# Down projection of an encoder step: one level of Strassen, seven quarter products for a pair of output tiles

## Chip, cores and metric

The kernel runs on one core of one Trainium2 chip. The metric is the device time of one execution in microseconds; lower is better.

## The reference, cut to what matters

One step of a hybrid encoder for 512 prompt rows and 64 sample rows (576 tokens, `TOK`), with `D_MODEL` 1024 and `D_FF` 4096, all in float32. The change touches only the last part of it:

```python
def merge_ffn(x, oa, ob, gates, w_proj_a, w_proj_b, w_out, g_norm2, w_up, w_down):
    ...
    x = x + merged @ w_out
    u = jnp.square(jax.nn.relu(rmsnorm(x, g_norm2) @ w_up))
    return x + u @ w_down
...
    y_prompt = rmsnorm(xp, g_final)
    y_sample = rmsnorm(xs, g_final)
```

## The kernel before

Activations are kept transposed: features on the 128 partitions, 576 tokens along the free axis, in tiles of 128 features. `xT` holds the eight tiles of the residual stream. Float32 products are made of three passes of the faster format: each operand is split into a rounded high part and the rest (`w_hi`, `w_lo`; `a_hi`, `a_lo`; `h_hi`, `h_lo`), and high x high, high x low and low x high are added up in PSUM.

The unit of work is a panel (L1092): one output tile of 128 features. It runs over eight k-tiles; for each, three passes on two halves of 288 tokens (`HALF`), six matmuls of 128x288, so 48 matmuls, into the two banks of one of two buffers of `pan`. A weight panel comes in four slots of `w_hi` and `w_lo`. Four engines feed it: SyncE (SP) loads 256 columns of a weight, two panels, into one of two `raw` buffers (L358 to L363); ScalarE rounds a panel of 128x1024 into `w_hi` (L425) as soon as the panel whose slot it takes has been computed; GpSimd subtracts (`w_lo`, L376); and SP may reload `raw` once GpSimd is through.

The MLP goes in four rounds `c`. Each has eight up panels (1024 of the 4096 hidden features) and eight down panels that add this round's share to `xT`. After an up panel VectorE multiplies by the norm factors (`up_t`, L1034), makes the squared ReLU (`up_f`, L1036), ScalarE rounds it into `a_hi` (L672), VectorE subtracts into `a_lo` (L1039). After a down panel VectorE adds the two banks to `xT` (L1048). In the last round the down panels are taken by L1067, and squares for the final norm (L690, L1070) and transposes of finished tiles (L1429, taken by L1061 and L1063) are put between the panels; then follow the sums of squares (L1401), the mean (L1024), the scaling and the stores.

Each engine runs its own queue in order, written out by hand; semaphores join them. An operation that waits holds up all that stands behind it on its engine. `tile_out` tells that a panel is computed, `tile_taken` that its banks are free, `u_ready` that a hidden tile is split.

## Time and profile before

| what | us |
|---|---|
| three runs | 915.56, 916.02, 917.99 (median 916.02) |
| profiled execution, its own time | 917.14 |
| its span, first to last instruction | 915.0 |
| mean granted TensorE clock, share of full speed | 0.978 |
| PE busy | 867.7 |
| VectorE (DVE), ScalarE (ACT), GpSimd (POOL) busy | 485.1, 339.1, 330.6 |

The profile is one execution taken by the hardware profiler. PE is the matmul side of TensorE, PEld its weight loads. A row of a timeline gives the start within the span, the duration in microseconds, the engine, the line, the operation and its tiles (out<-in), and, in brackets, how long the engine had been idle and what ended that. Matmuls overlap one another, so their recorded durations are longer than the distance from one to the next. The granted clock is 1.00 at 2.4 GHz and 0.50 at 1.2 GHz.

### The profile page before, as it was taken

Reading aid. Unit: us, or ns where it says so; the run is one execution under the profiler, and the core shown is the slowest. Engines: PE = TensorE matmul, PEld = TensorE weight load, DVE = VectorE, ACT = ScalarE, POOL = GpSimd, SP = SyncE. Lnnn points to the kernel's source line nnn. Section 1 sums busy time; section 2 is a strip of 40 time slices with the busy share of each in tenths; the row PEclk is TensorE's granted clock in tenths of the full one; section 3 lists DMA queues with packets and bytes.
Section 4 is the critical chain, followed back from the end, with each engine's and each line's share of the span. In section 5 each row is a group of like instructions: output and inputs, shape, how many; then the busy total and the mean of one; then the engine's idle time right before and its main releaser. Section 6 shows DMA issues by size and latency. Waiting matters only on the chain.

```text
span 915.0 us, 16047 instructions
## 1 busy us (share of the span) xinstructions
PE 867.7 (95%) x6389; PEld 847.7 (93%) x6389; DVE 485.1 (53%) x803; ACT 339.1 (37%) x568; POOL 330.6 (36%) x150
## 2 busy tenths in 40 slices
PE   6987999999899797999999999999999999999994
PEld 4987999999898797999999999999999999999994
DVE  5557888435687868679435551045213541055543
ACT  4342676243457474863333221122212221132311
POOL 2441222322542737333433343444434343343410
PEclk9997999999999898999999999999999999999998
DMA  6741111523111111124322222122222222122102
GB/s 208 252 149 56 48 47 48 190 83 120 47 48 46 46 46 46 46 71 172 115 73 67 92 93 81 59 92 92 92 68 70 92 92 92 53 84 92 47 1 103
DMA packets 67386, 78.10 MB, mean 85 GB/s; under 512 B 2520, under 2 KB 62992, under 8 KB 66960
## 3 DMA queue, kind: packets, MB, share of 16 engines
q1 hardware_dynamic: 67200, 77.45, 26.0%
q8 instruction: 29, 0.48, 0.2%
q10 hardware_dynamic: 144, 0.07, 0.0%
q14 instruction: 13, 0.11, 0.0%
HBM read 70.15 MB, written 8.93 MB: 86 GB/s over the span
## 4 chain that ended last, share of the span: by engine, by line
PE 80%; DVE 10%; ACT 3%; issue 1%; ACTq 0%; DVEq 0%
PE pan L1088 71%; PE att L1266 5%; DVE sp L932 2%; PE att L1205 1%; DVE sp_lo L938 1%; DVE sp_hi L936 1%; DVE ob_lo L988 1%; PE att L1178 1%; DVE negm L835 1%; PE att L1195 1%; DVE sp L927 1%; DVE qkvT L765 1%; PE att L1344 1%; ACT s_sw L497 0%; PE att L1429 0%
## 5 line engine op out<-in xcount | busy, mean ns | idle before, releaser
L376 POOL TENSOR_TENSOR w_lo<-raw,w_hi 128x1024 fp32r<-128x1024 f32 x114 | 285.2, 2504 | 542.2 <-ACT w_hi L425 401.9
L1088 PE MATMUL pan<-a_hi,w_hi 128*128 128x288 f32 x1184 | 259.0, 301 | 1.6 <-DVE qkvT L765 1.6
L1088 PE MATMUL pan<-a_lo,w_hi 128*128 128x288 f32 x1184 | 256.5, 299 | 0.0
L1088 PE MATMUL pan<-a_hi,w_lo 128*128 128x288 f32 x1184 | 256.2, 298 | 0.0
L425 ACT ACTIVATE w_hi<-raw 128x1024 fp32r<-128x1024 f32 x92 | 97.1, 1059 | 282.0 <-PE pan L1088 281.8
L1088 PEld LDWEIGHTS pan<-a_hi,w_hi 128*128 128x128 f32 x1184 | 193.0, 192 | 3.5 <-issue 3.1
L1088 PEld LDWEIGHTS pan<-a_lo,w_hi 128*128 128x128 f32 x1184 | 193.6, 192 | 0.0
L1088 PEld LDWEIGHTS pan<-a_hi,w_lo 128*128 128x128 f32 x1184 | 193.5, 191 | 0.0
L1088 PE MATMUL pan<-h_hi,w_hi 128*128 128x288 f32 x512 | 109.9, 296 | 0.0
L1088 PE MATMUL pan<-h_hi,w_lo 128*128 128x288 f32 x512 | 109.7, 295 | 0.0
L1088 PE MATMUL pan<-h_lo,w_hi 128*128 128x288 f32 x512 | 109.6, 295 | 0.0
L1048 DVE TENSOR_TENSOR xT<-pan,xT 128x576 f32 x24 | 18.2, 758 | 124.5 <-PE pan L1088 124.5
L1088 PEld LDWEIGHTS pan<-h_hi,w_hi 128*128 128x128 f32 x512 | 82.6, 188 | 0.1
L1088 PEld LDWEIGHTS pan<-h_hi,w_lo 128*128 128x128 f32 x512 | 82.7, 188 | 0.0
L1088 PEld LDWEIGHTS pan<-h_lo,w_hi 128*128 128x128 f32 x512 | 82.6, 188 | 0.0
L1039 DVE TENSOR_TENSOR a_lo<-up_f,a_hi 128x576 f32 (+1 forms) x32 | 57.2, 1787 | 30.5 <-ACT a_hi L672 30.5
L1034 DVE TENSOR_TENSOR up_t<-pan,rms 128x576 f32<-128x576 f32 x32 | 24.2, 757 | 68.3 <-PE pan L1088 68.2
L672 ACT ACTIVATE a_hi<-up_f 128x576 f32 (+1 forms) x32 | 22.0, 688 | 33.7 <-DVE up_f L1036 33.7
L432 ACT ACTIVATE w_hi<-raw 128x1024 fp32r<-128x1024 f32 x18 | 18.7, 1051 | 38.2 <-PE pan L1088 38.2
L932 DVE TENSOR_TENSOR sp<-sp 128x256 f32<-128x256 f32 (+1 forms) x32 | 28.8, 899 | 1.1
L1036 DVE SCALAR_TENSOR_TENSOR up_f<-up_t 128x576 f32<-128x576 f32 x32 | 28.7, 896 | 1.1
L1266 PE MATMUL att<-sp_hi,suffix 128*128 128x256 f32 (+2 forms) x42 | 14.4, 353 | 15.1 <-DVE sp_lo L938 15.1
(204 smaller groups left out, 1089.0 us busy)
## 6 DMA issues: line engine op xcount, KB each, us to landing
raw<-in_w_in SPq DMA_DIRECT2D x34, 512.0 KB, 4.9
raw<-in_w_up SPq DMA_DIRECT2D x32, 512.0 KB, 4.6
raw<-in_w_down SPq DMA_DIRECT2D x32, 512.0 KB, 4.3
raw<-in_w_out SPq DMA_DIRECT2D x8, 512.0 KB, 4.0
x_spill<-xT SPq DMA_DIRECT2D x1, 2304.0 KB, 9.6
xT<-x_spill SPq DMA_DIRECT2D x1, 2304.0 KB, 11.7
x_rows<-in_x_prompt SPq DMA_DIRECT2D x2, 1024.0 KB, 7.3
raw<-in_w_pa SPq DMA_DIRECT2D x4, 512.0 KB, 4.1
```

Source lines behind the costliest of these rows:

```text
L376: nc.gpsimd.tensor_tensor(w_lo[:, slot, :, :], raw[:, rs, :, j * P:(j + 1) * P], w_hi[:, slot, :, :].bitcast(F32), ALU.subtract).then_inc( ...
L425: nc.scalar.activation(w_hi[:, slot4(j), :, :], raw[:, 1 - j // 2, :, (j % 2) * P:(j % 2 + 1) * P], ACT.Copy).then_inc(w_hi_ready, 1)
L432: nc.scalar.activation(w_hi[:, n % 4, :, :], raw[:, n // 2 % 2, :, (n % 2) * P:(n % 2 + 1) * P], ACT.Copy).then_inc(w_hi_ready, 1)
L672: nc.scalar.activation(a_hi[:, i * 4 + j, :], up_f[:, j % 2, :], ACT.Copy).then_inc(u_hi_ready, 1)
L765: nc.vector.scalar_tensor_tensor(out=halves(qkvT[:, tile, :]), in0=pan_out(buf), scalar=qscale_of(tile), in1=halves(rms[:]), op0=ALU.mult, ...
L932: nc.vector.tensor_tensor(sp[:, to:to + w], sp[:, to:to + w], sp[:, late:late + w], ALU.add).then_inc(sp_added, 1)
L1034: nc.vector.tensor_tensor(halves(up_t[:, j % 2, :]), pan_out(j % 2), halves(rms[:]), ALU.mult).then_inc(tile_taken, 2)
L1036: nc.vector.scalar_tensor_tensor(out=up_f[:, j % 2, :], in0=up_t[:, j % 2, :], scalar=0.0, in1=up_t[:, j % 2, :], op0=ALU.max, op1=ALU.mul ...
L1039: nc.vector.tensor_tensor(a_lo[:, i * 4 + j, :], up_f[:, j % 2, :], a_hi[:, i * 4 + j, :].bitcast(F32), ALU.subtract).then_inc(u_ready, 1)
L1048: nc.vector.tensor_tensor(halves(xT[:, i * 4 + j, :]), pan_out(j % 2), halves(xT[:, i * 4 + j, :]), ALU.add).then_inc(tile_taken, 2)
L1088: got = nc.tensor.matmul(out[:, h, 0:HALF], w, x[:, h * HALF:(h + 1) * HALF], start=first and n == 0, stop=last and n == 2)
L1266: return nc.tensor.matmul(out, lhsT, rhs, start=start, stop=stop, skip_group_check=True)
```

## The change

The down projection of a round is a product of a 1024 x 1024 part of `w_down` with 1024 x 576 activations. For a pair `p` of output tiles, the weights are cut into four quarters (output tile 0 or 1, and k-half 0 or 1), the activations into four (k-half, token half). Strassen's scheme in Winograd's form gets the pair from seven products of quarters, P1 to P7, instead of eight. Each product is 4 k-tiles x 3 passes of 128x288 matmuls into one bank.

- The hidden units are kept as seven forms `F_hi`, `F_lo` in place of `a_hi`, `a_lo`: three plain quarters, and four sums and differences made by VectorE in `T_f`. One k-half consists of the even tiles, the other of the odd ones.
- The weights need four sums S1 to S4 (`S_f`), made by VectorE from `raw` (sum_1 to sum_4). ScalarE rounds plain quarters and sums (`pair_high`), GpSimd makes the low parts of the plain quarters (`pair_lo`), VectorE those of the sums (low_13, low_2, low_4).
- The products are added to `xT` one by one by VectorE (`take`). Bank A of a pair takes P1, then P6 and P7 on top of each other; bank C takes P5, then P3; two banks of `att` take P2 and P4. PE's order is P1, P2, P4, P6, P5, P7, P3. In pair 0 of a round, P2, P4, P6 and P5 first run over three of their four k-tiles and then finish.
- The up panels keep their form. The squares, transposes and adds of the last round are placed between the products; the last two tiles are transposed in the order 7, 6.
- SP's loads of `w_down` wait for the new semaphores, with the same bytes, and GpSimd's splits of the up panels stand in the same queue ahead of its lows for the pairs.

The diff, cut:

```diff
+        F_hi = at("F_hi", [P, 7, 4, HALF], F32R, aoff)
+        F_lo = work("F_lo", [P, 7, 4, HALF], 36864, F32R)
...
+        T_f = work("T_f", [P, 4, HALF], 78336)
+        S_f = work("S_f", [P, 4, 4, P], 82944)
...
+                    sp_.dma_start(raw[:, 1 - p % 2, 4 * h:4 * h + 4, :], w_down.rearrange("(c j two p) n -> c two p j n", two=2, j=4, p=P)
+                                  [c, h, :, :, p * 256:(p + 1) * 256]).then_inc(raw_in[1 - p % 2], 16)
...
+            def downs(c):
+                for p in range(4):
+                    if p < 2:
+                        sp_.wait_ge(w_lo_ready, up_panel(c, 5 + 2 * p) + 1)
+                    else:
+                        sp_.wait_ge(pair_lo, c * 8 + (2 * (p - 2) + 2))
+                        sp_.wait_ge(sum_ready, c * 16 + (4 * (p - 2) + 4))
+                    load_down(c, p)
...
+            for c in range(3):
+                downs(c)
+                for i in range(4):
+                    if i < 2:
+                        sp_.wait_ge(pair_lo, c * 8 + (2 * (i + 2) + 2))
+                        sp_.wait_ge(sum_ready, c * 16 + (4 * (i + 2) + 4))
+                    else:
+                        sp_.wait_ge(w_lo_ready, up_panel(c + 1, 2 * i - 3) + 1)
+                    load_up(c + 1, i)
+            downs(3)
...
-            with pool.Fori(9, BODIES) as b:
+            with pool.Fori(9, 12) as b:
...
+            with pool.Fori(0, 4) as c:
+                for n in range(8):
+                    split(slot4(n % 4), 1 - n // 2 % 2, n % 2, up_panel(c, n) + 1)
+                for p in range(4):
+                    rs = 1 - p % 2
+                    pool.wait_ge(d_hi, c * 20 + (5 * p + 1))
+                    nc.gpsimd.tensor_tensor(w_lo[:, 2, :, :], raw[:, rs, :, 0:P], w_hi[:, 2, :, :].bitcast(F32), ALU.subtract).then_inc(pair_lo, 1)
+                    pool.wait_ge(d_hi, c * 20 + (5 * p + 2))
+                    nc.gpsimd.tensor_tensor(w_lo[:, 3, 0:4, :], raw[:, rs, 4:8, P:2 * P], w_hi[:, 3, 0:4, :].bitcast(F32), ALU.subtract).then_inc(pair_lo, 1)
...
+            def pair_high(c, p, step):
+                rs = 1 - p % 2
+                if step == 0:
+                    act.wait_ge(raw_in[rs], down_raw(c, p))
+                    nc.scalar.activation(w_hi[:, 2, :, :], raw[:, rs, :, 0:P], ACT.Copy).then_inc(d_hi, 1)
+                elif step == 1:
+                    nc.scalar.activation(w_hi[:, 3, 0:4, :], raw[:, rs, 4:8, P:2 * P], ACT.Copy).then_inc(d_hi, 1)
+                    act.wait_ge(sum_ready, c * 16 + (4 * p + 2))
+                    nc.scalar.activation(w_hi[:, 3, 4:8, :], S_f[:, S_OF["S2"], :, :], ACT.Copy).then_inc(d_hi, 1)
+                elif step == 2:
+                    act.wait_ge(sum_ready, c * 16 + (4 * p + 3))
+                    nc.scalar.activation(w_hi[:, 0, :, :], S_f[:, 0:2, :, :].rearrange("p s j n -> p (s j) n"), ACT.Copy).then_inc(d_hi, 1)
+                else:
+                    act.wait_ge(sum_ready, c * 16 + (4 * p + 4))
+                    nc.scalar.activation(w_hi[:, 1, 0:4, :], S_f[:, S_OF["S4"], :, :], ACT.Copy).then_inc(d_hi, 1)
...
+            def up_tile(c, n, norm=False):
+                j = n // 2
+                act.wait_ge(tile_out, 2 * up_panel(c, n) + 2)
+                if n < 4:
+                    round_up(c, n + 4)
+                else:
+                    pair_high(c, 0, n - 4)
+                if norm:
+                    root(2)
+                act.wait_ge(uf_ready, c * 8 + (n + 1))
+                if n % 2 == 0:
+                    nc.scalar.activation(F_hi[:, 0, j, :], up_f[:, 0, 0:HALF], ACT.Copy).then_inc(u_hi_ready, 1)
+                else:
+                    nc.scalar.activation(F_hi[:, 1:3, j, :], halves(up_f[:, 1, :]), ACT.Copy).then_inc(u_hi_ready, 1)
+                    act.wait_ge(t_ready, c * 4 + (j + 1))
+                    nc.scalar.activation(F_hi[:, 3:7, j, :], T_f[:], ACT.Copy).then_inc(t_hi_ready, 1)
+            def down_pair(c, p):
+                for step, done in enumerate((2, 4, 6, 7)):
+                    act.wait_ge(prod_out, c * 28 + (7 * p + done))
+                    if p < 3:
+                        pair_high(c, p + 1, step)
+                    else:
+                        round_up(c + 1, step)
...
+            for p in range(3):
+                if p:
+                    for b in range(2):
+                        square(b, 2 * p - 2 + b, slice(0, TOK), 7 * (12 + p), 11 + 2 * p - 4 + b + 1 if p > 1 else None)
+                down_pair(3, p)
+            for b in range(2):
+                square(b, 4 + b, slice(0, TOK), 7 * 15, 14 + b)
+            square(0, 6, slice(0, HALF), 7 * 15 + 2, 16)
+            square(1, 7, slice(0, TOK), 7 * 15 + 6, 17)
+            square(0, 6, slice(HALF, TOK), 7 * 15 + 7, None)
...
+            def up_tile(c, n):
+                j, b, number = n // 2, n % 2, up_panel(c, n)
+                dve.wait_ge(tile_out, 2 * number + 2)
+                nc.vector.tensor_tensor(halves(up_t[:, b, :]), pan_out(b), halves(rms[:]), ALU.mult).then_inc(tile_taken, 2)
+                dve.wait_ge(tile_taken, 2 * number + 2)
+                nc.vector.scalar_tensor_tensor(out=up_f[:, b, :], in0=up_t[:, b, :], scalar=0.0, in1=up_t[:, b, :],
+                                               op0=ALU.max, op1=ALU.mult).then_inc(uf_ready, 1)
+                dve.wait_ge(uf_ready, c * 8 + (n + 1))
+                low, high = slice(0, HALF), slice(HALF, TOK)
+                if b == 0:
+                    nc.vector.tensor_tensor(T_f[:, 0, :], up_f[:, 0, high], up_f[:, 0, low], ALU.subtract).then_inc(t_part, 1)
+                    dve.wait_ge(u_hi_ready, c * 8 + (n + 1))
+                    nc.vector.tensor_tensor(F_lo[:, 0, j, :], up_f[:, 0, low], F_hi[:, 0, j, :].bitcast(F32), ALU.subtract).then_inc(forms_ready, 1)
+                else:
+                    dve.wait_ge(t_part, c * 8 + (2 * j + 1))
+                    nc.vector.tensor_tensor(T_f[:, 1, :], up_f[:, 1, high], T_f[:, 0, :], ALU.subtract).then_inc(t_part, 1)
+                    nc.vector.tensor_tensor(T_f[:, 2, :], up_f[:, 1, high], up_f[:, 0, high], ALU.subtract)
+                    dve.wait_ge(t_part, c * 8 + (2 * j + 2))
+                    nc.vector.tensor_tensor(T_f[:, 3, :], T_f[:, 1, :], up_f[:, 1, low], ALU.subtract).then_inc(t_ready, 1)
+                    dve.wait_ge(u_hi_ready, c * 8 + (n + 1))
...
+                    dve.wait_ge(t_hi_ready, c * 4 + (j + 1))
+                    nc.vector.tensor_tensor(F_lo[:, 3:7, j, :], T_f[:], F_hi[:, 3:7, j, :].bitcast(F32), ALU.subtract).then_inc(forms_ready, 1)
...
+            def sum_1(c, p):
+                dve.wait_ge(raw_in[1 - p % 2], down_raw(c, p))
+                if p or not isinstance(c, int) or c:
+                    dve.wait_ge(s_lo, c * 12 + 3 * p)
+                nc.vector.tensor_tensor(S_f[:, S_OF["S1"], :, :], quarter(p, 1, 0), quarter(p, 1, 1), ALU.add).then_inc(sum_ready, 1)
+            def sum_2(c, p):
+                dve.wait_ge(sum_ready, c * 16 + (4 * p + 1))
+                nc.vector.tensor_tensor(S_f[:, S_OF["S2"], :, :], S_f[:, S_OF["S1"], :, :], quarter(p, 0, 0), ALU.subtract).then_inc(sum_ready, 1)
...
+            def sum_4(c, p):
+                dve.wait_ge(sum_ready, c * 16 + (4 * p + 2))
+                nc.vector.tensor_tensor(S_f[:, S_OF["S4"], :, :], quarter(p, 0, 1), S_f[:, S_OF["S2"], :, :], ALU.subtract).then_inc(sum_ready, 1)
+            def low_2(c, p):
+                dve.wait_ge(d_hi, c * 20 + (5 * p + 3))
+                nc.vector.tensor_tensor(w_lo[:, 3, 4:8, :], S_f[:, S_OF["S2"], :, :], w_hi[:, 3, 4:8, :].bitcast(F32), ALU.subtract).then_inc(s_lo, 1)
+            def low_13(c, p):
+                dve.wait_ge(d_hi, c * 20 + (5 * p + 4))
+                nc.vector.tensor_tensor(w_lo[:, 0, :, :], S_f[:, 0:2, :, :].rearrange("p s j n -> p (s j) n"), w_hi[:, 0, :, :].bitcast(F32),
+                                        ALU.subtract).then_inc(s_lo, 1)
+            def low_4(c, p):
+                dve.wait_ge(d_hi, c * 20 + (5 * p + 5))
+                nc.vector.tensor_tensor(w_lo[:, 1, 0:4, :], S_f[:, S_OF["S4"], :, :], w_hi[:, 1, 0:4, :].bitcast(F32), ALU.subtract).then_inc(s_lo, 1)
+            def up_phase(c):
+                for n in range(8):
+                    up_tile(c, n)
+                    if n == 4:
+                        sum_1(c, 0)
+                        sum_2(c, 0)
+                        sum_3(c, 0)
+                        sum_4(c, 0)
+                    elif n == 5:
+                        low_2(c, 0)
+                    elif n == 6:
+                        low_13(c, 0)
...
+            def take(c, p, product, tile, cols, bank, op=ALU.add, before=0):
+                dve.wait_ge(prod_out, c * 28 + (7 * p + product))
+                if before:
+                    dve.wait_ge(taken, c * 28 + (TAKEN0 + 7 * p + before))
+                nc.vector.tensor_tensor(xT[:, tile, cols], xT[:, tile, cols], bank, op).then_inc(taken, 1)
+            def down_pair(c, p, rows_1=None, rows_2=None, adds=None):
+                low, high = slice(0, HALF), slice(HALF, TOK)
+                bank_a, bank_c = pan[:, p % 2, 0, 0:HALF], pan[:, p % 2, 1, 0:HALF]
+                if p:
+                    low_13(c, p)
+                low_4(c, p)
+                if p < 3:
+                    sum_1(c, p + 1)
+                take(c, p, 1, 2 * p, low, bank_a)
+                if p < 3:
+                    sum_2(c, p + 1)
+                take(c, p, 2, 2 * p, low, att[:, 1, 0:HALF], before=1)
+                if p < 3:
+                    sum_3(c, p + 1)
+                if adds:
+                    adds()
+                take(c, p, 3, 2 * p + 1, low, att[:, 0, 0:HALF], op=ALU.subtract)
+                if p < 3:
+                    sum_4(c, p + 1)
+                if rows_1:
+                    rows_1()
+                take(c, p, 4, 2 * p, high, bank_a)
+                take(c, p, 5, 2 * p + 1, high, bank_c)
+                if p < 3:
+                    low_2(c, p + 1)
+                if rows_2:
+                    rows_2()
+                dve.wait_ge(prod_out, c * 28 + (7 * p + 6))
+                dve.wait_ge(taken, c * 28 + (TAKEN0 + 7 * p + 5))
+                nc.vector.tensor_tensor(halves(xT[:, 2 * p + 1, :]), halves(xT[:, 2 * p + 1, :]), bank_a.unsqueeze(1).to_broadcast([P, 2, HALF]),
+                                        ALU.add).then_inc(taken, 1)
+                take(c, p, 7, 2 * p, high, bank_c, before=4)
+            up_phase(0)
...
+                add_squares(2 * p, 0)
+                add_squares(2 * p + 1, 1)
+            down_pair(3, 0)
+            for p in range(1, 4):
+                down_pair(3, p, rows_1=lambda: take_rows(2 * p - 2), rows_2=lambda: take_rows(2 * p - 1), adds=lambda: add_pair(p - 1))
+            add_squares(6, 0, slice(0, HALF))
+            add_squares(7, 1)
+            add_squares(8, 0, slice(HALF, TOK))
+            take_rows(KT - 2)
             take_rows(KT - 1)
             mean(2)
...
+            def product(out, slot, half, form, part=(0, 4), fresh=True):
+                for j in range(*part):
+                    k = 4 * half + j
+                    acc(out, w_hi[:, slot, k, :], F_hi[:, form, j, :], start=fresh and j == 0)
+                    acc(out, w_hi[:, slot, k, :], F_lo[:, form, j, :])
+                    got = acc(out, w_lo[:, slot, k, :], F_hi[:, form, j, :], stop=j == 3)
+                return got
...
+            def down_pair(c, p, rows_1=None, rows_2=None):
...
+                bank_a, bank_c = pan[:, p % 2, 0, 0:HALF], pan[:, p % 2, 1, 0:HALF]
+                if p < 2:
+                    pe.wait_ge(tile_taken, 2 * up_panel(c, 6 + p) + 2)
+                was_taken(-8)
+                pe.wait_ge(pair_lo, c * 8 + (2 * p + 1))
+                if p == 0:
+                    for j in range(4):
+                        forms(3 * j + 1)
+                        got = product(bank_a, 2, 0, 0, (j, j + 1))
+                    got.then_inc(prod_out, 1)
+                    was_taken(-5)
+                    p2((0, 3))
+                    was_taken(-4)
+                    pe.wait_ge(pair_lo, c * 8 + (2 * p + 2))
+                    p4((0, 3))
+                    was_taken(1)
+                    pe.wait_ge(s_lo, c * 12 + (3 * p + 1))
+                    p6((0, 3))
+                    pe.wait_ge(s_lo, c * 12 + (3 * p + 2))
+                    p5((0, 3))
+                    forms(11)
+                    p2((3, 4)).then_inc(prod_out, 1)
+                    forms(12)
+                    p4((3, 4)).then_inc(prod_out, 1)
+                    p6((3, 4)).then_inc(prod_out, 1)
+                    p5((3, 4)).then_inc(prod_out, 1)
+                else:
+                    product(bank_a, 2, 0, 0).then_inc(prod_out, 1)
+                    was_taken(-5)
+                    p2().then_inc(prod_out, 1)
+                    was_taken(-4)
+                    pe.wait_ge(pair_lo, c * 8 + (2 * p + 2))
+                    p4().then_inc(prod_out, 1)
+                    if rows_1:
+                        rows_1()
+                    was_taken(1)
+                    pe.wait_ge(s_lo, c * 12 + (3 * p + 1))
+                    p6().then_inc(prod_out, 1)
+                    was_taken(-7)
+                    pe.wait_ge(s_lo, c * 12 + (3 * p + 2))
+                    p5().then_inc(prod_out, 1)
+                    if rows_2:
+                        rows_2()
+                was_taken(4)
+                product(bank_a, 0, 1, 5, fresh=False).then_inc(prod_out, 1)
+                was_taken(5)
+                pe.wait_ge(s_lo, c * 12 + (3 * p + 3))
+                product(bank_c, 1, 0, 2, fresh=False).then_inc(prod_out, 1)
...
+                    if n < 2:
+                        pe.wait_ge(taken, c * 28 + (TAKEN0 + 7 * (n + 3)))
+                    panel(up_panel(c + 1, n), slot4(n % 4), n % 2, h_hi, h_lo)
+            def x_rows_out(n, taken_by):
+                rows, last = ROW_BANKS[n == KT - 1]
+                pe.wait_ge(taken, TAKEN0 + taken_by)
+                if 0 < n < KT - 1:
+                    pe.wait_ge(xo_ready, n)
                 for t in range(TT + 1):
-                    w, b0 = width(t), 2 * (n % 2)
-                    out = att[:, b0, t * P:(t + 1) * P] if t < TT else att[0:NEW, b0 + 1, 0:P]
-                    got = nc.tensor.transpose(out, xT[:, n, t * P:t * P + w], ident[:])
+                    out = rows[:, t * P:(t + 1) * P] if t < TT else last
+                    got = nc.tensor.transpose(out, xT[:, OUT_ORDER[n], t * P:t * P + width(t)], ident[:])
                 got.then_inc(xo_out, 1)
```

## Rows read from the trace of the kernel before

**Rows 1.** Page, first part: busy time, share of the span and instructions.
```profile
PE 867.7 (95%) x6389; PEld 847.7 (93%) x6389; DVE 485.1 (53%) x803; ACT 339.1 (37%) x568; POOL 330.6 (36%) x150
```
**Rows 2.** Busy time by stretch, columns PE, PEld, DVE, ACT, POOL, clock, DMA.
```profile
538.47:589.67 51.20, 51.20 (x387) 51.20 (x386) 8.94 (x10) 9.17 (x9) 19.41 (x8) 1.00 0.26 82
...
844.87:899.90 55.03, 55.03 (x422) 55.03 (x420) 26.20 (x30) 11.62 (x14) 12.31 (x5) 1.00 0.06 20
```
**Rows 3.** Timeline behind the end of an up panel, at 596.07.
```profile
596.07 0.43 PE L1088 MATMUL pan<-h_hi,w_hi 128*128 128x288 f32 x2
596.27 1.06 ACT L425 ACTIVATE w_hi<-raw 128x1024 fp32r<-128x1024 f32 x1 [5.34 <-PE pan L1088]
...
596.34 0.76 DVE L1034 TENSOR_TENSOR up_t<-pan,rms 128x576 f32<-128x576 f32 x1 [5.59 <-PE pan L1088]
...
597.41 2.73 POOL L376 TENSOR_TENSOR w_lo<-raw,w_hi 128x1024 fp32r<-128x1024 f32 x1 [4.01 <-ACT w_hi L425]
...
598.01 0.69 ACT L672 ACTIVATE a_hi<-up_f 128x576 f32 x1 [0.68 <-DVE up_f L1036]
...
598.85 1.90 DVE L1039 TENSOR_TENSOR a_lo<-up_f,a_hi 128x576 f32 x1 [0.96 <-ACT a_hi L672]
```
**Rows 4.** Timeline, a GpSimd and a VectorE operation that start together.
```profile
533.47 2.38 POOL L376 TENSOR_TENSOR w_lo<-raw,w_hi 128x1024 fp32r<-128x1024 f32 x1 [3.73 <-ACT w_hi L425]
533.50 2.97 DVE L1036 SCALAR_TENSOR_TENSOR up_f<-up_t 128x576 f32<-128x576 f32 x1
```
**Rows 5.** Timeline in the attention stage, VectorE and GpSimd.
```profile
265.16 0.68 DVE L985 TENSOR_TENSOR sp<-att,ob_hi 64x512 f32<-64x512 f32 x1 [1.64 <-ACT ob_hi L636]
265.26 1.29 POOL L391 TENSOR_TENSOR q_lo<-qkvT,q_hi 64x512 fp32r<-64x512 f32 x1
...
265.96 1.13 DVE L988 TENSOR_TENSOR ob_lo<-sp,ob_lo 64x512 f32 x1
266.60 1.64 POOL L392 TENSOR_TENSOR k_st<-qkvT,k_st 64x512 fp32r<-64x512 f32 x1
```
**Rows 6.** Timeline of VectorE, two operations in a row.
```profile
258.72 0.69 DVE L974 TENSOR_TENSOR v_st<-vR,v_st 128x512 fp32r<-128x512 f32 x1
...
259.32 0.68 DVE L978 TENSOR_TENSOR sp_lo<-sp,sp_hi 128x512 fp32r<-128x512 f32 x1
```
**Rows 7.** VectorE by line and form: count, busy us, mean ns.
```profile
L777 DVE TENSOR_TENSOR qa_st<-qkvT,qa_st 64x2304 fp32r<-64x2304 f32 x2 | 5.1, 2554 | 1.1 <-ACT qa_st L481 1.1
```
**Rows 8.** Timeline of PE, matmuls into one bank of `att`.
```profile
256.08 0.28 PE L1266 MATMUL att<-sp_hi,suffix 128*128 128x256 f32 x1
256.20 0.28 PE L1266 MATMUL att<-sp_lo,suffix 128*128 128x256 f32 x1
```
**Rows 9.** Timeline of the last round: transposes between panels, and the mean.
```profile
893.10 0.71 PE L1429 MATMUL att<-ident,xT 128*128 128x128 f32 x5
...
900.03 0.71 PE L1429 MATMUL att<-ident,xT 128*128 128x128 f32 x5
...
904.77 0.16 DVE L1024 TENSOR_SCALAR ss<-att 128x4 f32<-128x4 f32 x1 [0.62 <-PE att L1401]
```
**Rows 10.** Busy time by stretch, as rows 2: two stretches at a lower clock.
```profile
86.72:90.12 3.40, 3.40 (x18) 3.38 (x16) 1.49 (x8) 1.88 (x8) 0.00 (x0) 0.50 0.00 0
...
359.80:366.50 6.70, 5.52 (x23) 5.14 (x22) 5.66 (x10) 1.58 (x3) 0.85 (x1) 0.50 0.00 0
```
**Rows 11.** Timeline of PE in the first of them, twelve matmuls from 86.98 on.
```profile
86.98 0.68 PE L1088 MATMUL pan<-a_hi,w_hi 128*128 128x288 f32 x2
...
89.86 0.31 PE L1205 MATMUL att<-pT_hi,va_st 128*64 128x128 f32 x1
```
**Rows 12.** Whom PE waited for: us in total, times, longest us.
```profile
PE att L1266 <- DVE sp_lo L938: 15.1, 7, 3.7
...
PE att L1195 <- ACT s_sw L507: 2.4, 1, 2.4
```
**Rows 13.** Page, DMA issues: count, KB each, us to landing.
```profile
raw<-in_w_down SPq DMA_DIRECT2D x32, 512.0 KB, 4.3
```

172 lines of the change are left out of this document (86 added, 86 removed).

## The prediction

> **What bounds the kernel now.** I read the page's first part, then its costliest groups, then the busy time of single stages. TensorE is busy for 95% of the span [rows 1], nearly all of it the 128x288 matmuls of L1088. In the MLP it never rests: one round of the down projection (eight panels) takes 51.20 us with PE at 51.20, VectorE at 8.94, GpSimd at 19.41, clock 1.00 [rows 2]. A panel is 48 matmuls, so one costs 51.20/384 = 0.1333 us. Only matmuls set the time, and each matmul removed is 0.1333 us, as long as the other engines keep up. Whether they do is read from their rows, next.
>
> **The gain.** A pair of output tiles takes seven products of 4x3 matmuls, 84, in place of 96: 12 x 0.1333 = 1.6 us less, 11.2 instead of 12.8. Sixteen pairs: 25.6 us. Twelve matmuls in a row now go to one bank. The nearest rows are matmuls of 256 columns into one bank, 0.12 us apart [rows 8], so I take 0.1333 for 288; the bank costs nothing.
>
> **Prices of the new work.** VectorE: 512 elements with two SBUF inputs show 0.69 us and leave the engine 0.60 us later [rows 6]; 2304 elements take 2.55 us and 576 take 0.76, a slope of 1.04 ns per element [rows 3, 7]. So the spacing of two operations is 0.37 us for 288, 0.60 for 512, 1.14 for 1024, 1.27 for 1152, and 0.10 more where the second needs the first's result. ScalarE: 1.06 for 1024, 0.69 for 576 [rows 3], so about 0.63 for 512 and 1.17 for 1152 (estimates from these two). From the boundary of two products, ScalarE starts after 0.20 us, VectorE after 0.27, and GpSimd 1.14 after ScalarE's start [rows 3]. GpSimd: 2.39 for 1024, 1.29 for 512 [rows 4, 5].
>
> **The lock.** VectorE's up_f, started 0.03 us after a GpSimd operation of 2.38 us, took 2.97 in place of 0.76, ending 0.62 after GpSimd did [rows 4]. a_lo, at 598.85, ended 0.61 after GpSimd [rows 3]. At 266.55 the waiting VectorE operation went first and the next GpSimd one was stretched from 1.29 to 1.64 [rows 5]. So the one that starts first blocks the other to its end, and the one already waiting goes next. An operation that reads PSUM (265.16) isn't blocked [rows 5]. The takes (PSUM + xT) are therefore free of it, but the sums S1 to S4, the lows, T and F_lo all read SBUF twice. The Trainium skill (SBUF — State Buffer, "SBUF: two separate sides") calls the shared port pair an exclusive lock in which the loser fully blocks. By that rule, the trace agrees; were it a split of bandwidth, a sum would take about twice its 0.60 us instead of up to 3 us, and the result would be that of the no-lock rival below.
>
> **Pairs 1 and 2 of a round** (zero is the boundary to P1; PE nominally starts P2 at 1.6, P4 3.2, P6 4.8, P5 6.4, P7 8.0, P3 9.6). VectorE: take 7 of the pair before at 0.27, low_13 0.64, low_4 1.78, sum_1 2.50, take 1 3.10, sum_2 3.47, take 2 4.07, sum_3 4.44. GpSimd's first low is ready at 3.2 + 0.20 + 1.14 = 4.54. Sum_3 thus starts 0.10 us ahead; GpSimd runs from 5.1 to 7.5; take 3 lies beside it; sum_4 is blocked until 7.5 and ends at 8.05; take 4 ends at 8.45. P7 accumulates in take 4's bank and waits for it: PE loses 0.5 us. Pair: 11.7. (If GpSimd wins the 0.10 us race: it runs 4.54 to 6.93, sum_3 ends at 7.5, GpSimd's second low 7.5 to 8.8, sum_4 9.35, take 4 9.75: PE loses 1.8, pair 13.0.)
>
> **Pair 3** has no sums and no GpSimd operation ahead of take 4: 11.2.
>
> **Pair 0** (zero is the end of up panel 7). PE runs P1 for 1.6 and three quarters of P2 and of P4, to 4.0, then must see take 1 before P6 enters the same bank. But take 1 is queued on VectorE behind all of up tile 7: up_t 0.27, up_f 1.06, T 1.85 to 3.05, F_lo of 576 2.97, ScalarE's T_hi 3.1 to 4.3, F_lo of 1152 4.4, low_4 5.68, sum_1 6.40, take 1 7.0 to 7.46. PE waits 4.0 to 7.5: 3.5 us. Then P6, P5 and the last quarters; P2 is out at 10.3, P5 at 11.5. Take 2 10.6, sum_3 10.98, take 3 11.58, sum_4 asked at 11.96; GpSimd asks at 10.3 + 0.29 + 1.06 + 0.09 = 11.74 and holds the lock until 14.13, so sum_4 ends at 14.7 and take 4 at 15.1. P7 wanted to start at 11.5: 3.6 us. Pair 0: 11.2 + 3.5 + 3.6 = 18.3.
>
> **Rounds 0 to 2:** 18.3 + 2 x 11.7 + 11.2 = 52.9 against 51.2 [rows 2], +1.7 each, +5.2.
>
> **Round 3** holds transposes of the output too: a panel there is 900.03 - 893.10 = 6.93 us, 0.53 of it transposes [rows 9], and the stretch from panel 7's end to the last panel's is 55.0 [rows 2]. New: pair 0 18.3. In pairs 1 and 2 VectorE has two adds of squares (0.76 each, lockable) and take_rows (0.9) between sum_3 and take 4; with both GpSimd lows between them take_rows ends at 11.8 and take 4 at 12.2, while PE has finished P5 at 8.5 and its next transpose waits for take_rows: 3.3 us. Each 15.6. Pair 3 12.3. Sum 61.8: +6.8. The tail from the last matmul to the mean was 904.77 - 900.03 = 4.7 [rows 9]; half a tile of squares and P3's shorter take save about 0.8.
>
> **Up panels.** Per two tiles VectorE has 7.5 us of work, plus up to 2 x 2.4 behind GpSimd's splits: 12.3 of 12.8. It runs 1.6 us late after odd tiles, about 3 late at tile 5 where the sums of pair 0 lie, and is on time at tile 7. PE needs a tile two panels on, 6.4 us of cover, so I cost this at nothing; without the cover it is 1 to 2 us a round. SP now issues loads behind pair_lo and sum_ready; a load lands in 4.3 us [rows 13], and the tightest (up load 2, issued 10 us into pair 3, wanted 6.6 into the next round) has 2 to 3 us spare. Three jumps to the head of a longer loop: nothing to 1 us each.
>
> **The clock.** After PE's waits of 2.4 us (for s_sw) and 3.7 us (for sp_lo) [rows 12] the granted clock was 0.50 (1.2 GHz) for 3.4 to 6.8 us [rows 10]; 12 matmuls then took 89.86 - 86.98 = 2.88 us in place of 1.60 [rows 11]. 3.4 us of it cost 3.4 x 0.444 = 1.5. There will be ten waits of 3.3 to 3.6 us (two in each pair 0, one each in pairs 1 and 2 of round 3): +15 if each lowers the clock once, between 0 and 30. The 1.8 us waits are below any that did so here.
>
> **Sum.** +5.2 + 6.8 - 0.8 + 15 = +26.2 on the profiled execution's 917.1 (span 915.0): 943.3. That execution lies 1.1 above the median of the runs, so 942.2.
>
> **Rivals.**
> - GpSimd wins the race in pairs 1 and 2 of rounds 0 to 2: 6 x 1.3 = 7.8 more, 950. It decides on 0.10 us; a register wait more on VectorE does it.
> - The clock stays high, or falls for few of the waits: 916 + 11 to 19, 927 to 935.
> - No lock for these operations: pair 0 loses 3.5 and 1.5 (16.2), pairs 1 to 3 take 11.2, a round 49.8; -4.2 for three rounds, -1.9 and -0.8 at the end, plus 0 to 6 for four waits: 909 to 915. Against it stand rows 3 to 5.
> - The other side: all new work is hidden and the 25.6 us and 0.8 of the tail come in: 889.6. This is so if take 1 is done within 4.0 us of up panel 7 (and take 4 within 8.0 of a pair's start). VectorE's least chain up to take 1 is 7 us, so it needs the order in its queue to be other than I read.
> - VectorE falls behind in the up panels as well, or clock and lock lengthen one another: over 955.
>
> **How the numbers follow.** Forecast as summed, 0.41; race lost 0.23; high clock 0.18; no lock 0.08; full gain 0.03; beyond 955 0.07. The likeliest is 942. The range 926 to 955 holds the first three, 0.82. Faster by over 0.3% (about what a measurement can tell here, 2.7 us) is the full gain and most of no lock: 0.10; within 0.3% 0.04; slower 0.86.
>
> **What would show it.** PE busy per down round about 45 us in a longer stretch; PE waiting for VectorE's take 1 (3.5 us) and take 4 (3.6) once per round each; sum_4 at 2 to 3 us mean instead of 0.69; S sums of pair 1 with GpSimd's 128x1024 ahead of them; clock 0.50 stretches after the waits; VectorE busy for over 100 us more than before. I am wrong if pair 0 lasts under 14 us, if sum_4 shows 0.69, or if the up panels are not 6.4 us apart.

## The result, and the profile after

The changed kernel takes 946.36 us (944.48 to 950.34), the kernel before 916.84 beside it: ratio 1.0333, 95% interval 1.0309 to 1.0356. It is 29.5 us slower. The forecast was 942, slower, in a range of 926 to 955.

The page's first part, where [rows 1] stood before; and from the groups by line, VectorE's four sums of weights S4, S1, S2, S3, in that order (count | busy us, mean ns):

```profile
PE 860.4 (91%) x6197; PEld 836.4 (89%) x6197; DVE 650.4 (69%) x1076; ACT 382.2 (41%) x633; POOL 316.4 (34%) x150
```
```profile
L1192 DVE TENSOR_TENSOR S_f<-raw,S_f 128x512 f32<-128x512 f32 x16 | 30.1, 1880 | 0.0
L1178 DVE TENSOR_TENSOR S_f<-raw 128x512 f32<-128x512 f32 x16 | 11.0, 690 | 0.6
L1183 DVE TENSOR_TENSOR S_f<-S_f,raw 128x512 f32<-128x512 f32 x16 | 11.0, 686 | 0.1
L1187 DVE TENSOR_TENSOR S_f<-raw 128x512 f32<-128x512 f32 x16 | 11.0, 685 | 0.0
```

192 matmuls are gone, VectorE is busy for 165.3 us more (time in which it stands blocked counts as busy), and the span is 942.4. Three of the sums cost the 0.69 us that the form costs anywhere; sum_4 costs 1.88 in the mean. Next the busy time by stretch, columns as in [rows 2]: pairs 0 to 3 of the first down round, the up panels behind it, and the last down round.

```profile
538.56:559.69 21.13, 14.52 (x87) 14.05 (x86) 13.47 (x19) 5.65 (x7) 4.03 (x2) 0.84 0.13 40
559.69:571.35 11.66, 11.44 (x87) 11.21 (x86) 10.07 (x14) 3.92 (x5) 4.55 (x2) 1.00 0.15 45
571.35:583.03 11.68, 11.46 (x87) 11.23 (x86) 10.08 (x14) 3.92 (x5) 4.47 (x2) 1.00 0.28 87
583.03:594.23 11.20, 11.20 (x87) 11.20 (x86) 5.13 (x9) 3.82 (x4) 4.98 (x3) 1.00 0.21 73
...
594.21:645.41 51.20, 51.20 (x386) 51.20 (x385) 37.95 (x44) 15.96 (x19) 19.27 (x8) 1.00 0.33 103
...
859.93:928.33 68.40, 55.31 (x370) 54.40 (x369) 50.12 (x75) 19.99 (x27) 12.26 (x6) 0.88 0.05 16
```

The reader sees the whole case here. Pair 3, 11.20 us, has the promised gain. The up panels take 51.20 us although VectorE is busy for 38 of them. Pair 0 takes 21.13 us with TensorE busy for 14.5, at clock 0.84. The four down rounds take 55.65, 54.38, 57.74 and, to the last product, 68.3 us; before they took 51.2 three times and 54.4. That is 14.2 + 13.9 us more. The tail behind the last product is 0.8 shorter, and 915.0 + 28.1 - 0.8 = 942.3 is the span.

The timeline of pair 0 shows both waits, and the waits by partner show their sum over the kernel (us in total, times, longest):

```profile
544.12 0.68 DVE L1208 TENSOR_TENSOR w_lo<-S_f,w_hi 128x512 fp32r<-128x512 f32 x1
544.84 0.69 DVE L1178 TENSOR_TENSOR S_f<-raw 128x512 f32<-128x512 f32 x1
545.45 0.45 DVE L1229 TENSOR_TENSOR xT<-xT,pan 128x288 f32<-128x288 f32 x1
...
545.95 0.61 PE L1496 MATMUL pan<-F_hi,w_hi 128*128 128x288 f32 x1 [3.24 <-DVE xT L1229]
...
551.55 2.34 POOL L478 TENSOR_TENSOR w_lo<-raw,w_hi 128x1024 fp32r<-128x1024 f32 x1 [23.18 <-ACT w_hi L739]
...
551.75 2.69 DVE L1192 TENSOR_TENSOR S_f<-raw,S_f 128x512 f32<-128x512 f32 x1
554.36 0.81 DVE L1229 TENSOR_TENSOR xT<-xT,pan 128x288 f32<-128x288 f32 x2
...
554.86 0.40 PE L1496 MATMUL pan<-F_hi,w_hi 128*128 128x288 f32 x1 [3.38 <-DVE xT L1229]
```
```profile
PE pan L1496 <- DVE xT L1229: 28.6, 14, 3.9
...
PE att L1744 <- DVE x_out L1283: 5.9, 2, 3.0
```

P6 waits for take 1 (L1229 at 545.45), which stands behind VectorE's work on up tile 7, low_4 and sum_1. P7 waits for take 4, which stands behind sum_4, and sum_4 waits for GpSimd's 2.34 us low. In pairs 1 and 2 it is the close race that was forecast:

```profile
564.12 0.68 DVE L1187 TENSOR_TENSOR S_f<-raw 128x512 f32<-128x512 f32 x1
564.73 0.45 DVE L1229 TENSOR_TENSOR xT<-xT,att 128x288 f32<-128x288 f32 x1
565.09 2.53 DVE L1192 TENSOR_TENSOR S_f<-raw,S_f 128x512 f32<-128x512 f32 x1
```
```profile
564.20 2.87 POOL L478 TENSOR_TENSOR w_lo<-raw,w_hi 128x1024 fp32r<-128x1024 f32 x1 [8.63 <-ACT w_hi L739]
```

Sum_3 asks 0.08 us ahead of GpSimd and keeps its 0.68; GpSimd grows from 2.34 to 2.87; sum_4 is blocked. The last part of the loss is the clock, in two stretches of the columns of [rows 2]:

```profile
545.41:548.82 3.41, 2.87 (x12) 2.87 (x13) 1.09 (x3) 0.00 (x0) 0.00 (x0) 0.50 0.00 0
757.03:763.86 6.83, 5.48 (x23) 5.48 (x24) 1.87 (x4) 0.00 (x0) 0.00 (x0) 0.50 0.00 0
```

There are eight such stretches in the MLP, four of 3.41 us and four of 6.83, 41.0 us in all. Each begins late in one of the ten waits of 2.96 to 3.87 us or soon behind it; the waits that begin at 649.56 and 892.23 have none. 6.0 of the 41.0 us lie within the waits themselves, where a slow clock costs nothing. In the other 35.0 the clock costs what the prediction read from the kernel before, and the first of the two rows shows it again: twelve matmuls in 2.87 us in place of 1.60. That is 35.0 x 0.444 = 15.5 us.

### The profile page after: what moved, and what is told of

It reads as the page before. It is cut to its first block, busy times and chain, and to the rows that moved or that the text cites. A ratio compares the mean times of both kernels' runs of the same rounds, so it can differ in the third digit from the quotient of the medians.

```text
span 942.4 us, 16010 instructions
## 1 busy us (share of the span) xinstructions
PE 860.4 (91%) x6197; PEld 836.4 (89%) x6197; DVE 650.4 (69%) x1076; ACT 382.2 (41%) x633; POOL 316.4 (34%) x150
## 4 chain that ended last, share of the span: by engine, by line
PE 70%; DVE 17%; ACT 4%; issue 4%; DVEq 0%; ACTq 0%
PE pan L1318 47%; PE pan L1496 11%; PE att L1496 7%; DVE S_f L1192 2%; DVE sp L1046 2%; DVE xT L1229 2%; PE att L1435 1%; DVE sq_sum L1289 1%; DVE sp_lo L1052 1%; DVE sp_hi L1050 1%; DVE ob_lo L1102 1%; PE att L1408 1%; DVE negm L949 1%; PE att L1425 1%; DVE sp L1041 1%
## 5 line engine op out<-in xcount | busy, mean ns | idle before, releaser
L1318 PE MATMUL pan<-a_hi,w_hi 128*128 128x288 f32 x672 | 148.5, 303 | 1.9 <-DVE qkvT L879 1.9
L1318 PE MATMUL pan<-a_lo,w_hi 128*128 128x288 f32 x672 | 146.3, 300 | 0.0
L1318 PE MATMUL pan<-a_hi,w_lo 128*128 128x288 f32 x672 | 146.0, 299 | 0.0
L1496 PE MATMUL pan<-F_hi,w_hi 128*128 128x288 f32 x320 | 103.7, 324 | 28.6 <-DVE xT L1229 28.6
L1318 PEld LDWEIGHTS pan<-a_hi,w_hi 128*128 128x128 f32 x672 | 110.5, 194 | 3.7 <-issue 3.4
L1318 PEld LDWEIGHTS pan<-a_hi,w_lo 128*128 128x128 f32 x672 | 110.8, 193 | 0.0
L1318 PEld LDWEIGHTS pan<-a_lo,w_hi 128*128 128x128 f32 x672 | 110.6, 193 | 0.0
L1496 PE MATMUL pan<-F_lo,w_hi 128*128 128x288 f32 x320 | 100.8, 315 | 0.0
L1496 PE MATMUL pan<-F_hi,w_lo 128*128 128x288 f32 x320 | 100.5, 314 | 0.0
L732 ACT ACTIVATE w_hi<-raw 128x1024 fp32r<-128x1024 f32 x28 | 29.7, 1062 | 61.4 <-PE pan L1318 39.5
```

The lines of the kernel that those rows point to most:

```text
L732: nc.scalar.activation(w_hi[:, slot4(n % 4), :, :], raw[:, 1 - n // 2 % 2, :, (n % 2) * P:(n % 2 + 1) * P], ACT.Copy).then_inc(w_hi_ready, 1)
L1318: got = nc.tensor.matmul(out[:, h, 0:HALF], w, x[:, h * HALF:(h + 1) * HALF], start=first and n == 0, stop=last and n == 2)
L1496: return nc.tensor.matmul(out, lhsT, rhs, start=start, stop=stop, skip_group_check=True)
```

## The experiments

Each kernel is the changed one with the edit shown, unless told otherwise. The sum of the prediction has four terms to be tested: the place of take 1, the place of sum_4 behind the lock, the clock, and the race between sum_3 and GpSimd. Then comes what is left when all are gone. The rival explanation throughout is that VectorE's mere load (69% busy) is what costs, in which case no order of its queue could win.

**Take 1 earlier.** It goes into up tile 7, between the two F_lo operations, where P1's end is near.

```diff
+                    if n == 7:
+                        take(c, 0, 1, 0, slice(0, HALF), pan[:, 0, 0, 0:HALF])
                     dve.wait_ge(t_hi_ready, c * 4 + (j + 1))
...
-                take(c, p, 1, 2 * p, low, bank_a)
+                if p:
+                    take(c, p, 1, 2 * p, low, bank_a)
```

> Only the place of pair 0's take 1 in VectorE's queue changes: it goes into up tile 7, behind the first F_lo and ahead of F_lo of 1152, low_4 and sum_1. My theory (PE waits for takes that are queued behind other VectorE work): the 3.2 us wait ahead of P6 in pair 0 falls to 0.2 or less, the wait ahead of P7 stays at 3.3 to 3.7 us, four waits of 3.2 us and some of the low clock behind them go: 926 to 932. Rival (VectorE has simply too much work per pair, so the wait ahead of P7 takes over what the first one loses): 943 to 948.

Measured: 925.74 us (ratio 1.0115, 1.0085 to 1.0146). Timeline of VectorE and PE in its pair 0:

```profile
541.72 0.45 DVE L1231 TENSOR_TENSOR xT<-xT,pan 128x288 f32<-128x288 f32 x1
...
547.04 2.47 DVE L1194 TENSOR_TENSOR S_f<-raw,S_f 128x512 f32<-128x512 f32 x1
```
```profile
549.93 0.40 PE L1499 MATMUL pan<-F_hi,w_hi 128*128 128x288 f32 x1 [3.46 <-DVE xT L1231]
```

P6's wait is gone, and P7's stands at 3.46. The rounds fell to 50.97, 51.20, 51.19 and 64.0 us, and the low clock from 41.0 to 20.5 us; the time is 0.3 us under the expected range. The wait was a matter of order, not of load: no work was taken away.

In the last round the rival is right in part: P7's wait there grew from 3.29 to 4.96 us. A memset of `sq_sum` (0.54 us) stands ahead of low_4 in that round, VectorE is later, and sum_3 comes 0.25 us behind GpSimd (timelines of VectorE and GpSimd):

```profile
853.66 2.65 DVE L1189 TENSOR_TENSOR S_f<-raw 128x512 f32<-128x512 f32 x1
```
```profile
853.41 2.34 POOL L478 TENSOR_TENSOR w_lo<-raw,w_hi 128x1024 fp32r<-128x1024 f32 x1 [18.54 <-ACT w_hi L739]
```

Sum_3 is blocked here in place of sum_4: a race lost in a kernel that was not built for it.

**Sum_4 later.** It goes behind take 5, so that take 4 isn't queued behind the lock.

```diff
                 take(c, p, 3, 2 * p + 1, low, att[:, 0, 0:HALF], op=ALU.subtract)
-                if p < 3:
-                    sum_4(c, p + 1)
...
                 if p < 3:
+                    sum_4(c, p + 1)
                     low_2(c, p + 1)
```

> Only sum_4 moves, from ahead of take 4 to behind take 5. My theory: the wait for take 4 in pair 0 falls from 3.4 to about 0.9 us and the one in pair 2 from 0.5 to 0; but sum_4 and low_2, still blocked behind GpSimd's two lows, end about 1.5 us into pair 1, whose sum_2 and sum_3 then lose the lock, so pair 1 gets a wait of about 2 us: 1.3 us less a round, 2.7 less in the last one, and about half of the low clock: 932 to 939. Rival (the order doesn't matter, the lock does): 943 to 948.

Measured: 925.91 us (1.0099, 1.0071 to 1.0127), 6 us below the range that I had written. P7's wait in pair 0 fell from 3.38 to 0.77. In pairs 1 and 2 of rounds 0 to 2 the place of sum_4 makes sum_3 the blocked one (timeline of VectorE, then of GpSimd):

```profile
562.10 2.53 DVE L1187 TENSOR_TENSOR S_f<-raw 128x512 f32<-128x512 f32 x1
564.55 0.44 DVE L1229 TENSOR_TENSOR xT<-xT,att 128x288 f32<-128x288 f32 x1
...
565.64 0.68 DVE L1192 TENSOR_TENSOR S_f<-raw,S_f 128x512 f32<-128x512 f32 x1
```
```profile
561.25 2.84 POOL L478 TENSOR_TENSOR w_lo<-raw,w_hi 128x1024 fp32r<-128x1024 f32 x1 [4.44 <-ACT w_hi L739]
```

I had priced that at some 2 us a pair; it cost 0.54 to 0.71, since takes 3, 4 and 5 follow the blocked sum at once. The miss is one of size, and the low clock halved here too (20.5 us).

**Both.** The two edits together.

> Both moves of the two kernels before. My theory: pair 0 12.6 us in place of 18.3 plus low clock, pair 1 12.1, pairs 2 and 3 11.2, last round 55.6: 47.1 a round, 22 us less, and another 8 to 12 from the clock: 911 to 918. Rival (too much work on VectorE): over 935.

Measured: 908.41 us (0.9920, 0.9897 to 0.9943), 2.6 us under the expected range. Rounds 46.9, 46.9, 46.5, 60.3; low clock 6.8 us. The last round is longer than the expected 55.6: sum_3 is blocked there as before (2.66 us), and waits of 3.66, 2.36 and 2.35 us are left. The low clock fell by more than expected. The edits alone gave 20.6 and 20.5 us, together 38.0 of the 41.1: they are nearly separate costs. The changed arithmetic is now faster than the kernel before, by nothing but the order of two operations.

**The lock.** GpSimd's two lows for a pair are cut from 1024 and 512 columns to 32, so they hold the lock for little (recorded 0.25 to 0.77 us, blocked time included); VectorE's queue is unchanged. The kernel leaves out the low part of the plain weight quarters. The first of the two is shown:

```diff
-                    nc.gpsimd.tensor_tensor(w_lo[:, 2, :, :], raw[:, rs, :, 0:P], w_hi[:, 2, :, :].bitcast(F32), ALU.subtract).then_inc(pair_lo, 1)
+                    nc.gpsimd.tensor_tensor(w_lo[:, 2, 0:1, 0:32], raw[:, rs, 0:1, 0:32], w_hi[:, 2, 0:1, 0:32].bitcast(F32), ALU.subtract).then_inc(pair_lo, 1)
```

> GpSimd's two lows for the down weights are cut to 128x32 each, so they hold the lock for 0.2 us instead of 2.4 and 1.3; the low part of the plain weight quarters is left out that way, the order of all queues is kept. My theory (both order and lock count): sum_4 shows 0.69 us mean in place of 1.88, the wait ahead of P7 in pair 0 falls from 3.4 to about 1.4, pairs 1 and 2 take 11.2, the pairs of the last round 12.3, and the 3.2 us wait for take 1 stays, with its low clock: 917 to 927. Rival A (the lock is all): 889 to 895. Rival B (no lock, sum_4 is slow for another reason, such as its operands): 943 to 948.

Measured: 914.31 us over ten runs (0.9984, 0.9962 to 1.0005), 2.7 us under the expected range: only three of its waits were followed by low clock (10.2 us). Its sum_4:

```profile
L1192 DVE TENSOR_TENSOR S_f<-raw,S_f 128x512 f32<-128x512 f32 x16 | 10.9, 684 | 0.0
```

1880 ns became 684 with nothing changed on VectorE: the 1.2 us were GpSimd's. P7's wait fell to 1.37, pairs 1 and 2 lost theirs, and P6's wait for take 1 stayed at 3.29, as it has nothing to do with the lock. Together with the first edit this splits pair 0's loss into queue and lock.

**The clock.** TensorE gets 24 matmuls into an unused bank in each of pair 0's two waits, which otherwise stay.

```diff
                     p4((0, 3))
+                    fill(24)
                     was_taken(1)
...
                     p5((3, 4)).then_inc(prod_out, 1)
+                    fill(24)
```

> In pair 0 of each round PE runs 24 matmuls of 128x288 into an unused bank while it waits ahead of P6, and 24 more ahead of P7 (3.2 us each, of waits of 3.2 to 3.4); nothing else changes. My theory: the granted clock stays at 1.00 through pair 0, rounds 0 to 2 take 52.4 to 53 us in place of 55.7, 54.4 and 57.7, and the time falls by 11 to 15 us: 931 to 936. Rival (the low clock costs nothing, as PE has slack there): 944 to 948. If the fill delays the products behind it, up to 3 us more.

Measured: 931.48 us (1.0161, 1.0127 to 1.0195), with more work and the same semaphores. Its first down round:

```profile
537.53:590.44 52.91, 52.12 (x386) 51.20 (x385) 38.80 (x56) 17.32 (x21) 18.07 (x9) 1.00 0.19 61
```

Rounds 52.91, 52.67, 52.93 at clock 1.00: the prediction's clockless 52.9. The low clock left is 6.8 us, both in the last round behind its 2.96 us waits. The four rounds differ from the changed kernel's by 12.5 us, and 6.8 x 0.444 = 3.0 remain: 15.5 us, the same price by another way.

**The race, first attempt.** A short memset (128x128) on VectorE ahead of sum_3 in pairs 1 and 2, to make it arrive behind GpSimd.

```diff
                 take(c, p, 2, 2 * p, low, att[:, 1, 0:HALF], before=1)
+                if p in (1, 2):
+                    nc.vector.memset(T_f[:, 0, 0:P], 0.0)
```

> A memset of 128x128 stands ahead of sum_3 in pairs 1 and 2: VectorE asks for sum_3 some 0.2 us later, and so behind GpSimd's first low, where it was 0.08 us ahead. My theory: sum_3 is blocked to the end of the 2.4 us low, the pairs take 13.0 in place of 11.7, six of them: 7 to 9 us more, 953 to 956. Rival (the lock is shared, or order in the race doesn't matter): 946 to 948.

Measured: 938.72 us (1.0248, 1.0194 to 1.0301), a miss. The edit didn't do what it was for: sum_3, at 563.12, still took 0.63 us, though GpSimd had started at 563.07 (2.95 us). The kernel is even below the changed one, with 27.3 us of low clock in its profiled execution in place of 41.0, 4.1 us less by the price above. Without the clock its four down rounds are 0.6 us longer than those of the changed kernel: the clock scatters by more than the edit costs.

**The race, second attempt.** A longer memset (128x576), and the changed kernel once more beside it as a control.

```diff
                 take(c, p, 2, 2 * p, low, att[:, 1, 0:HALF], before=1)
+                if p in (1, 2):
+                    nc.vector.memset(T_f[:, 0:2, :], 0.0)
```

> As the kernel with the 128x128 memset ahead of sum_3 in pairs 1 and 2, which delayed sum_3 by less than 0.1 us and so left it ahead of GpSimd; the memset is 128x576 here, and sum_3 is asked for some 0.45 us later, 0.3 us behind GpSimd's start. My theory: sum_3 shows 2.5 us or more in these pairs, they take 12.7 to 13.1 us in place of 11.7, and the six of rounds 0 to 2 cost 6 to 9 us against the changed kernel run beside it. Rival (VectorE isn't blocked, or gets the lost time back ahead of take 4): within 1 us a pair, under 3 us in all.

> The changed kernel itself, as the neighbour of the kernel with the longer memset, and to see how far its low clock varies from one chip or run to the next. Theory: 936 to 950, its spread (wider than that of the kernel before) following the total length of the low clock.

Measured: 946.86 us (1.0325, 1.0282 to 1.0368) against 942.95 for the changed kernel (1.0292, 1.0236 to 1.0348). The difference of 3.9 is within the scatter of four runs each, so the rows must tell. Without the clock the four down rounds are 4.4 us longer than the control's; eight added memsets of 0.54 us come to 4.3, so nothing is left for a lost race. Again the race wasn't lost:

```profile
566.21 3.45 POOL L478 TENSOR_TENSOR w_lo<-raw,w_hi 128x1024 fp32r<-128x1024 f32 x1 [8.58 <-ACT w_hi L739]
...
566.33 0.54 DVE L1245 MEMSET T_f<- 128x576 f32 x1
...
566.79 0.63 DVE L1187 TENSOR_TENSOR S_f<-raw 128x512 f32<-128x512 f32 x1
```

By the record GpSimd started first, and yet both the memset and sum_3 went through at full speed, while GpSimd's 2.39 us became 3.45, longer by about their sum. So the memset was the wrong tool: with it in place VectorE kept the lock. Why is not shown.

**The race, third attempt.** In its place an operation that reads `att` from PSUM, which the prediction held to be free of the lock, in pairs 1 and 2 of rounds 0 to 2. It reads 288 columns, not the 128 of the text below, and takes 0.45 us.

```diff
+                if p in (1, 2) and rows_1 is None:
+                    nc.vector.tensor_tensor(T_f[:, 0, :], rms[:, 0:HALF], att[:, 3, 0:HALF], ALU.mult)
```

> The changed kernel; in pairs 1 and 2 of the first three down rounds VectorE gets one operation ahead of sum_3 that reads its large operand from PSUM and only 128 columns of it (some 0.3 to 0.4 us), so that sum_3 is asked later than it was, behind the recorded start of GpSimd's pair low (in the changed kernel sum_3 started at 564.12 and GpSimd at 564.20). Nothing is left out of the computation. Theory that the order of arrival decides: sum_3 is now the one that is blocked (2.5 us or more in place of 0.68), sum_4 behind it is not (about 0.7), take 4 comes some 1 to 1.4 us later than in the changed kernel, pairs 1 and 2 take about 13 us in place of 11.7, and the six pairs add 7 to 9 us to the neighbour of this kernel that has no such operation (942.95 to 946.36), so 949 to 956. Rival, that VectorE following back to back keeps its right whatever GpSimd asked: sum_3 stays at about 0.7, sum_4 is blocked as before, the pairs grow by at most the added 0.4 us each, 2.4 us in all, and with the low clock's own scatter the time is 936 to 949.

Measured: 948.19 us (1.0347, 1.0330 to 1.0364). Timelines of GpSimd, VectorE and PE, then the two pairs by stretch:

```profile
562.95 2.39 POOL L478 TENSOR_TENSOR w_lo<-raw,w_hi 128x1024 fp32r<-128x1024 f32 x1 [8.65 <-ACT w_hi L739]
```
```profile
562.87 0.45 DVE L1245 TENSOR_TENSOR T_f<-rms,att 128x288 f32<-128x288 f32 x1
563.23 2.66 DVE L1187 TENSOR_TENSOR S_f<-raw 128x512 f32<-128x512 f32 x1
565.81 0.44 DVE L1229 TENSOR_TENSOR xT<-xT,att 128x288 f32<-128x288 f32 x1
566.17 1.40 DVE L1192 TENSOR_TENSOR S_f<-raw,S_f 128x512 f32<-128x512 f32 x1
```
```profile
568.00 0.40 PE L1498 MATMUL pan<-F_hi,w_hi 128*128 128x288 f32 x1 [1.43 <-DVE xT L1229]
```
```profile
558.42:571.39 12.97, 11.54 (x87) 11.30 (x86) 10.93 (x15) 3.92 (x5) 3.70 (x2) 1.00 0.23 76
571.39:584.30 12.91, 11.39 (x86) 11.15 (x85) 11.02 (x15) 3.92 (x5) 3.80 (x2) 1.00 0.25 81
```

Now the race is lost: GpSimd keeps its 2.39, sum_3 is blocked and ends 0.55 us after it, sum_4 is blocked for a while by the second low, and a pair takes 12.9 to 13.0 us in place of 11.7. The prediction had put the lost race at 13.0. The total, 948.19, is 0.8 short of what this theory expected and falls within what the rival expected, so the total alone decides nothing; the rows do. The four down rounds are 5.0 us longer than in the control's profiled execution, which lost 1.9 us more to the clock (35.8 us of it outside the waits, against 31.6): 6.9 us, where six pairs at 1.3 are 7.8.

**The ceiling.** The kernel before, with every second down panel over six of its eight k-tiles: the seven eighths of the matmuls without any of the new work (a quarter of those panels' sum is left out).

```diff
-                for n in range(*part):
+                for n in range(part[0], min(part[1], last)):
...
-                        panel(first_panel(c * 4 + i + 14) + j, slot4(j), j % 2, a_hi, a_lo, ready=(u_ready, c * 8) if j == 0 else None)
+                        panel(first_panel(c * 4 + i + 14) + j, slot4(j), j % 2, a_hi, a_lo, ready=(u_ready, c * 8) if j == 0 else None, last=KT - 2 * (j % 2))
```

> The kernel before, with the odd down panels run over six of their eight k-tiles: the same 192 matmuls fewer, without any new work (a quarter of each odd panel's sum is left out). Theory: a matmul is worth 0.1333 us and nothing else limits the down rounds, 25.6 us less: 890 to 893. Rival (loads, rounding or lows set in when panels are shorter): above 895.

Measured: 891.59 us (0.9722, 0.9689 to 0.9756), rounds 44.8 three times and 48.0. The 192 matmuls are worth 25.8 us, and this is the best that the change could reach, but for its tail, which is about 1 us shorter.

**A new order.** The whole computation, with VectorE's queue rewritten: in each pair takes 1 to 4, for which PE waits, stand ahead of the sums (but for sum_1 in pair 0), and the sums come where GpSimd has little to do. In the last round the second transposes of pairs 1 and 2 move behind P3, which is a change on TensorE.

```diff
+                if p == 0:
+                    order = "l4 s1 t2 t3 t4 t5 t6 t7 s2 s3 s4 l2"
+                elif not rows_1:
+                    order = "t1 l13 t2 t3 t4 l4 t5 s1 s2 t6 s3 l2 s4 t7"
+                elif p < 3:
+                    order = "l13 l4 t1 t2 t3 r1 t4 s1 t5 s2 adds t6 s3 s4 t7 r2 l2"
+                else:
+                    order = "l13 l4 t1 t2 adds t3 r1 t4 t5 r2 t6 t7"
```

(t is a take, s a sum, l a low part, r take_rows; take 1 of pair 0 is in up tile 7 as above.)

> The same operations with VectorE's queue in another order: takes 1 to 5 go ahead of the sums wherever a product is out, sums 2 to 4 of the next pair fill the gaps behind take 5, and in the last round the squares are added after take 5 and the second transposes come after P3. My theory: pair 0 11.5 us, the others 11.2, a round 45.2 in place of 51.2 of the kernel before, last round 47.8 in place of 55.0, clock 1.00 throughout: 889 to 896, 20 to 28 us below the kernel before. Rival (VectorE and GpSimd have too much work together, waits come back elsewhere): 905 to 925.

Measured: 891.42 us (0.9719, 0.9691 to 0.9746). First down round by stretch, PE's waits for takes over the kernel, and the sums of pair 1 on VectorE:

```profile
537.20:582.60 45.40, 45.23 (x338) 44.78 (x337) 32.63 (x56) 17.39 (x21) 16.21 (x8) 1.00 0.23 71
```
```profile
PE pan L1514 <- DVE xT L1231: 0.9, 4, 0.4
```
```profile
549.90 0.68 DVE L1185 TENSOR_TENSOR S_f<-S_f,raw 128x512 f32<-128x512 f32 x1
550.50 0.68 DVE L1189 TENSOR_TENSOR S_f<-raw 128x512 f32<-128x512 f32 x1
551.11 0.69 DVE L1194 TENSOR_TENSOR S_f<-raw,S_f 128x512 f32<-128x512 f32 x1
```

28.6 us of waiting became 0.9, the waits of the transposes are gone too, and no down round has any low clock. The rounds take 45.4, 44.9, 44.9 and 49.0 us, 1.8 more than the ceiling's in all; the shorter tail makes up for 1.1 of it, and the time is that of the ceiling. Nearly all of the new work is hidden. This version beats both kernels, the one before by 26 us. VectorE is still busy for 70% of the span, with the same 1076 operations, so the rival of mere load is out. In the first three rounds only VectorE's order changed; of the last round's gain a part can be that of the moved transposes, which was not tested alone.

## Why the prediction was right

The terms of the sum, against what the profile of the changed kernel and the experiments gave:

| term | forecast | measured |
|---|---|---|
| pair 0, without clock | 18.3 | 21.13 - 2.8 of low clock = 18.3 |
| pairs 1 and 2 | 11.7 | 11.66, 11.68 |
| pair 3 | 11.2 | 11.20 |
| rounds 0 to 2 over before, without clock | +5.2 | 14.2 - 9.3 = +4.9 |
| last round, without clock | 61.8 | 68.3 - 6.3 = 62.0 |
| up panels | 0 | 51.20 against 51.20 |
| tail | -0.8 | -0.8 |
| clock | +15 | +15.5 |

- **The total.** By the profiled executions the loss was 944.48 - 917.14 = 27.3 us, where +26.2 was forecast. The rest of the distance from 942.2 to the median of 946.36 lies in the step from one execution to the median: the prediction took off 1.1 us for it, but the profiled execution of the changed kernel was the fastest of its four runs, 1.9 below their median (two of the others had a mean clock of 0.951 and 0.952 in place of 0.956).
- **Reading the queue.** Take 1 was forecast at 7.0 to 7.46 us after up panel 7 and came at 6.9 to 7.3; its effect is shown by moving it (20.6 us less, clock included).
- **The lock.** Sum_4 was blocked as read from [rows 3, 4], and the short lows freed it. The no-lock rival had put such a kernel at 909 to 915; with GpSimd's part cut away it was 914.3. That a PSUM operation is free of the lock could not be read from the row at 265.16, which starts ahead of GpSimd's; it shows in the changed kernel, where take 3, at 564.73, takes its 0.45 us beside GpSimd's low. The Trainium skill's rule (SBUF — State Buffer, "SBUF: two separate sides"), that of two engines at the shared port pair one fully blocks the other, fits the third attempt at the race: 0.68 us became 2.66 for the one that came 0.28 us later. The kernel with take 1 earlier shows the same in its last round (2.65 us, 0.25 us later). In the runs with a memset sum_3 isn't blocked though GpSimd's start is recorded ahead of it, which this rule alone doesn't explain.
- **The race.** The margin was forecast at 0.10 us and was 0.08; its price, 1.3 us a pair, was shown by losing it (12.9 to 13.0 against 11.7). The operation that was put in to lose it is in that price.
- **The clock.** The sum is right for a reason that is only partly right. Not each of the ten waits lowered the clock, eight did, and four of them for twice the 3.4 us assumed; the part that fell into the waits cost nothing. That these made up for one another is luck; the 0 to 30 was the honest size.
- **Small errors.** The idle times in the rows (3.24, 3.38, 2.96, and 0.22 to 0.35 in pairs 1 and 2) are 0.16 us short of what PE loses, as the last matmul ahead of a wait is recorded longer than its 0.1333 us. From start to start PE lost 3.40 and 3.54 us in pair 0, where 3.5 and 3.6 were forecast, 3.1 at the transposes in place of 3.3, and 0.4 to 0.5 in pairs 1 and 2 in place of 0.5. The last round's pair 0 lost 4.03 us ahead of P6, as the prediction had left out the memset of `sq_sum`. The jumps to the loop heads, priced at nothing to 1 us each, cost nothing. The last round before is 54.4 us from its first down matmul (845.64), where the prediction took 55.0 from a stretch that began within the last up panel, so its surplus was 7.4 by the same reading, not 6.8, and 7.6 as measured.
- **The full-gain rival.** It had 0.03 here, rightly for this queue. But the prediction's condition for it, "the order in its queue to be other than I read", is what the new order made true, and it then gave 891.4 where the rival had said 889.6.

## What to carry to other kernels

When matmuls are traded for work on an engine that had been idle, ask of each new operation who is queued behind it, not how busy the engine becomes: here two operations in the wrong place cost 38 us, lock and clock included, and in the new order VectorE is busy for 138.5 us more than in the kernel before at a cost of some 2 us. Takes that free a PSUM bank go ahead of work that prepares the next pair, and operations with two SBUF inputs go where GpSimd has none. Ten waits of about 3 us on TensorE lost 34.5 us here and 15.5 more through the clock, so judge a schedule by its longest waits as well as by their sum.

## What the runs showed that I had not expected

- A memset on VectorE and the sum right behind it went through at full speed although GpSimd's recorded start lay 0.12 us ahead of the memset: GpSimd took 3.45 us in place of 2.39. With the short memset, which started 0.03 us ahead of GpSimd, it took 2.95. An operation reading PSUM in the same place gave no such cover (sum_3 2.66 us). Whether the memset takes the lock over, or GpSimd's recorded start is earlier than its grip on the lock, stays open.
- The low clock isn't a fixed consequence of a wait. In the changed kernel the 3.24 us wait at 649.56 was followed by none, the same wait at 542.71 led to 3.41 us and that at 755.14 to 6.83. No wait of 1.5 us or less in any run was followed by a low stretch in the down rounds; the shortest that was, at 2.35 us, stands in the last round of the kernel with both edits, where an equal one had none. Its sum differed from 27 to 41 us between kernels with nearly the same waits. The times scatter with it: 9 us in four runs of the control, whose slower runs have the lower mean clock, and 3 us in five runs of the new order, which has none in the down rounds. What decides whether a wait lowers the clock stays open.
- Twelve matmuls in a row into one bank keep the 0.1333 us pace of matmuls spread over two.
